# Twelve gathered value rows weighted by ScalarE and added by GpSimd during the second index decode, instead of by VectorE in the down phase

## The chip, the cores and the metric

One core of one Trainium2 chip runs the program. The metric is the device time of one execution in microseconds (us), taken as the median of the runs.

## The reference, cut to what matters

One decoder layer for 1024 prompt tokens and 8 sample tokens: a mixer (mLSTM and retention heads), then the PEER channel mixer, which is where the change lies:

```python
def peer_ffn(x, w_query, sub_keys, u_tab, v_tab):
    ...
    s1, i1 = lax.top_k(s[:, :, 0], PEER_TOPK)
    s2, i2 = lax.top_k(s[:, :, 1], PEER_TOPK)
    ...
    top_s, top_pos = lax.top_k(cand_s, PEER_TOPK)
    e_idx = jnp.take_along_axis(cand_i, top_pos, axis=-1)
    gate = jax.nn.softmax(top_s, axis=-1)
    ...
        a = jax.nn.gelu(jnp.einsum('thkd,td->thk', u_tab[eb], xb).astype(jnp.float32), approximate=False)
        return jnp.einsum('thk,thkd->td', (gb * a).astype(v_tab.dtype), v_tab[eb])
```

Each token picks 8 heads x 16 = 128 of 16384 experts, and its output is the sum of 128 rows of `peer_v` (1024 numbers each), each row times a weight: gate times gelu. Then comes a final norm.

## The kernel before, in words

The prompt tokens stand in 8 tiles of 128. For tiles 0 to 3 all experts are computed densely (matrix products over the whole table, with a weight of zero where an expert was not picked). For tiles 6 and 7 both the u side and the v side are fetched: one indirect DMA brings, for the 128 tokens of a tile, one row each (128 x 1024 f32, 512 KB, called a row here), and VectorE multiplies it by a weight per token and adds it into the tile's sum. Tiles 4 and 5 take their activations from the dense u side and fetch the v rows. Tiles 6 and 7 have 256 such v rows, tiles 4 and 5 another 256. Sums of tiles 6 and 7 are in `yt`, of tiles 4 and 5 in `y_late`.

The 256 rows of tiles 6 and 7 are added in three places: `K2_ADDS` = 168 in the second search stage, `TAIL` = 24 at the end of the stage that builds the gates, and the rest, `KEPT` = 64, in the down phase. The stages, each a block at whose end all engines wait for each other:

- **The first search stage** (from 752 us), with the first decode behind it. Here GpSimd computes `u_lo` (L1280), the one place where it does arithmetic on a 128x1024 tile.
- **The second search stage** ends at about 1905 us.
- **The second decode**, "d2", 1905 to 1975 us: `decode` (L1470 and on) turns the positions found by the search into expert indices and gates. It runs beside six u tiles. A u tile e is: SyncE loads the raw weights, ScalarE rounds them (`u_high`, L1275), VectorE subtracts (`u_low`, L1280), TensorE runs 48 products (`u_unit`, L1286 to L1288), ScalarE takes the gelu twice (`u_gelu`, L1329, one per half of the tokens), SyncE stores. VectorE's decode work is a chain of operations over `late` (L1550 to L1572), then for each of six token tiles 16 `SCALAR_TENSOR_TENSOR` into `oh` (L1580), for two of them also additions (L1597, L1601), then a chain of casts (L1610 to L1631). GpSimd has nothing to do here.
- **The gate stage**, 1975 to 2227 us: `g_p`, `gbuf` (L2048, L2077), with the last u tiles; GpSimd fetches 144 columns of activations (`PICKS`, L2004) and then the `TAIL` rows (L2013).
- **The down phase**, from 2245 us: 64 pairs of dense expert blocks. Per pair SyncE loads 2 MB into one of 4 slots (L134, L136, L138), ScalarE rounds `v_hi` twice (L2277) and `w_hi` (L2279), VectorE computes `wf` twice (L2325), `v_lo` twice (L2330) and `w_lo` (L2334), and TensorE runs 48 products of 512 columns (L2249 to L2254). Beside it GpSimd fetches `NADD` = 320 rows into a ring of 8 (L2204), and VectorE adds them (L2347). The order is written out by hand: behind pair n come the adds from `due(n)` to `due(n + 1)`:

```python
KEPT = NG - K2_ADDS - TAIL
NADD = KEPT + NG2
FROM = [1, 16, 62]
DONE = [0, KEPT, NADD]
```

so `KEPT` rows are spread evenly over pairs 1 to 15 and the 256 late rows over pairs 16 to 61. Between the rows GpSimd also fetches the last 112 columns of activations, called picks, two for every three rows (L2195), tied to the row's number. A `v_hi` of pair n waits until TensorE is done with pair n - 2; fetching row n waits until row n - 8 is added.

Of the kernel before, what the change touches and what calls it, by code (L numbers as in the profile page):

```python
# [11 lines left out]
F32R = mybir.dt.float32r  # L12
U32 = mybir.dt.uint32
# [3 lines left out]
ALU = mybir.AluOpType  # L17
ACT = mybir.ActivationFunctionType
AX = mybir.AxisListType

P = 128
D = 1024
ND = D // P
SEQ = 1024
NC = SEQ // P
NS = 8
T = SEQ + NS
# [4 lines left out]
PH, NK, TOPK = 8, 128, 16  # L32
SUB = 64
DENSE = 768
TG = DENSE // P
GT = NC - TG
NG = GT * P
NU = NG + NS
TV = 4
VD = TV * P  # L40
# [8 lines left out]
E_K1, E_D1, E_K2, E_D2 = 10, 4, 78 + NLATE, 6  # L49
E_GATES = 3 * NSUB  # L50
G0 = E_K1 + E_D1 + E_K2 + E_D2
K2_ADDS = 168
PICKS = 144
TAIL = 24
FULL, LATER, EARLY = range(3)
NJOB = NK + NLATE
# [11 lines left out]
def rows(t):  # L68

    return P if t < NC else NS  # L70
# [143 lines left out]
def mixer_stages(nc, A, O, own, up, sb, ps, sem, keep, expire, ident, x2_dram, hs_dram, twin, late, first_query):  # L214
# [27 lines left out]
    with ExitStack() as st, nc.Block() as block:  # L242
# [52 lines left out]
        row = [dm0[:, 0:D], gate[:, 1].rearrange("p t n -> p (t n)")[:, 0:D]]  # L295
        row_in = [sem(f"h_row_in{i}") for i in range(2)]
# [733 lines left out]
                wo_low(dve, j, wo_b)  # L1030

    old = expire()
    hn_hi = sb(up, "hn_hi", [P, ND, T], F32R, side="right")
    with nc.sbuf_tensor("hn_lo_r", [P, ND, T], F32R, side="right") as hn_lo:
        pass
    hn_low32 = sb(up, "hn_lo", [P, ND, T], side="right")
# [179 lines left out]
                            ALU.subtract).then_inc(first_query.lo_done, 1)  # L1216

    old[1].close()
    return hn_hi, hn_lo, hn_low32


def up_phase(nc, A, own, sb, ps, sem, ident, hn, x2_dram, hs_dram, g_dram, a_dram, a_late, ysb, yt, cols, idx, wt, gate_tok, picked, av, late,
             picks_dram, first_query, old):


    hn_hi, hn_lo, hn_low32 = hn
    ys = ysb[:NS, :]
    gates_late = cols[:, 3 * NG2:4 * NG2]
    u_raw = sb(own, "u_raw", [P, 2, ND, P])
# [124 lines left out]
    def tile_out(act, e):  # L1354
        if e + 2 < NJOB:
            u_high(act, e + 2, e + 2, (e + 2) // 3)
        if KINDS[e] == FULL:
            for g in range(2):
                u_gelu(act, e, g)
        else:  # L1360
            part_gelu(act, e, e, KINDS[e], early_stores(e) if KINDS[e] == EARLY else e // 2)
# [105 lines left out]
            for q in range(G):  # L1467
                ch.mark(v.max_index(place(q)[:, 8:16], best(q)[:, 8:16], crest[:r, q, :]))

    def decode(both, name, E0, E1, tiles, by_pe, by_tok, area):  # L1470


        ti, tops, posn, turned = both
        t0, n = tiles.start, len(tiles)
        with ExitStack() as st, nc.Block() as block:  # L1475
            K8 = PH * TOPK
            W = n * K8
            area = sb(st, name + "area", [P, 8 * W + VD]) if area is None else area
            ident_b = sb(st, name + "ident", [P, P], BF16)
            i1 = area[:, 0:2 * W].rearrange("p (t i h k) -> p t i h k", i=2, h=PH, k=TOPK)  # L1480
            ab = area[:, 2 * W:4 * W].rearrange("p (t i k) -> p t i k", i=2, k=K8)
            gt, slot, edge = (area[:, x * W:(x + 1) * W].rearrange("p (t k) -> p t k", k=K8) for x in (4, 6, 7))
            se = area[:, 5 * W:6 * W].rearrange("p (t h k) -> p t h k", h=PH, k=TOPK)
            left = area[:, 8 * W:8 * W + VD]
            ab_u = sb(st, name + "abu", [P, n, 2, K8], U32)
            oh = sb(st, name + "oh", [P, 2, TOPK, 2, K8], BF16)
            sm = sb(st, name + "sum", [P, n * PH, 2])
            e_tok = sb(st, name + "e_tok", [P, len(by_tok), 2, NK])
            NP3 = sum(rows(t) for t in by_pe)
            e3T = sb(st, name + "e3T", [P, 3, NP3])  # L1490
            idx_f = sb(st, name + "idxf", [P, 2 * NG2 + NS])
            pt = [ps(st, f"{name}t{i}") for i in range(2)]
            diff_done, exp_done, ident_done, oh_done, gt_done, t_done, t_out, chain = (
# [1 line left out]
            ORDER = [*by_pe, *by_tok]  # L1495
            PET = len(by_pe)
            AHEAD = 2

            @block.sync
            def _(sp):  # L1500
# [23 lines left out]
            @block.scalar  # L1524
            def _(act):
                nc.scalar.activation(ident_b[:, :], ident[:, :], ACT.Copy).then_inc(ident_done, 1)
                act.wait_ge(diff_done, 1)
                nc.scalar.activation(se[:, :, :, :], se[:, :, :, :], ACT.Exp).then_inc(exp_done, 1)
                for e in range(E0, E0 + AHEAD):
                    tile_out(act, e)  # L1530
                for i, t in enumerate(by_pe):
                    b, r = i % 2, rows(t)
                    act.wait_ge(t_done, i + 1)
                    nc.scalar.activation(e3T[:, :, i * P:i * P + r],
                                         pt[b][:, 0:3 * P].rearrange("p (q n) -> p q n", q=3)[:, :, 0:r],
                                         ACT.Copy).then_inc(t_out, 1)
                    tile_out(act, E0 + AHEAD + i)
                for e in range(E0 + AHEAD + PET, E1):
                    tile_out(act, e)

            @block.vector
            def _(dve):
                v = nc.vector
                ch = Chain(dve, chain)
                if NC in tiles:
# [13 lines left out]
                                      ti[:, :].rearrange("p t i h k -> p (t i h k)")))  # L1559
                ch.wait(ch.n)  # L1560
                a, b = ab[:, :, 0, :], ab[:, :, 1, :]
                ch.link(v.tensor_copy(ab[:, :, :, :].rearrange("p t i k -> p (t i k)"),
                                      ab_u[:, :, :, :].rearrange("p t i k -> p (t i k)")))
                ch.link(v.tensor_scalar(a, a, -1.0, 0.0, ALU.add, ALU.max))
                ch.link(v.scalar_tensor_tensor(a, b, -6.0, a, ALU.add, ALU.max))
                ch.link(v.scalar_tensor_tensor(a, slot[:, :, :], -48.0, a, ALU.add, ALU.max))
# [8 lines left out]
                for i, t in enumerate(ORDER):  # L1575
# [17 lines left out]
                    if i >= PET:  # L1593
# [5 lines left out]
                        q = i - PET  # L1599
                        kept, c = (gate_tok, (t - TG) * NK) if t >= TG else (gates_late, (t - TV) * NK)  # L1600
# [17 lines left out]
                else:  # L1618
                    ch.wait(ch.n)
                    dve.wait_ge(iota_in, 32)  # L1620
                    for q in range(len(by_tok)):
                        c = slice(q * NK, (q + 1) * NK)
# [10 lines left out]
    with ExitStack() as both:  # L1633
        ti = sb(both, "ti", [P, NT - TG, 2, PH, TOPK], U32)
# [109 lines left out]
    with ExitStack() as both:  # L1744
# [4 lines left out]
        with ExitStack() as st, nc.Block() as block:  # L1749
            E0 = E_K1 + E_D1  # L1750
# [218 lines left out]

        eb = sb(own, "e_half", [P, 2, VD], F16, side="right")  # L1970
        gp = sb(own, "gate_parts", [P, 2, VD], F16, side="right")
        decode((ti, tops, posn, None), "d2_", G0 - E_D2, G0, range(0, TG), list(range(TV)), list(range(TV, TG)), late)


    g_late = late[:, :].rearrange("p (a b) -> p a b", b=SUB)
    with ExitStack() as st, nc.Block() as block:
# [20 lines left out]
        @block.gpsimd  # L1997
        def _(pool):

            acts = a_late.rearrange("e p (t o) -> (e p t) o", o=1)  # L2000
            for p in range(2):
                pool.wait_ge(l_out[p], 16 * (G0 // 2))
            for c in range(PICKS):
                nc.gpsimd.indirect_dma_start(  # L2004
                    out=picked[:, c:c + 1], out_offset=None, in_=acts,
                    in_offset=bass.IndirectOffsetOnAxis(ap=cols[:, NG2 + c:NG2 + c + 1].bitcast(U32), axis=0)
                ).then_inc(act_in[c // SUB], 16)
            pool.wait_ge(saved[0], 16 * NJ + 16)
            for n in range(TAIL):
                if n >= RING:  # L2010
                    pool.wait_ge(tail_done, n - RING + 1)
                c = K2_ADDS + n
                nc.gpsimd.indirect_dma_start(  # L2013
                    out=tail_ring[:, n % RING, :], out_offset=None, in_=A["peer_v"],
                    in_offset=bass.IndirectOffsetOnAxis(ap=idx[:, c:c + 1], axis=0)).then_inc(tail_in[n % RING], 16)
# [79 lines left out]
        def _(dve):  # L2095
# [29 lines left out]
            for x, e in enumerate(range(R0 + 1, NJOB)):  # L2125
                u_low(dve, nc.vector, e, e)
                for n in range(TAIL * x // (NJOB - R0 - 1), TAIL * (x + 1) // (NJOB - R0 - 1)):
                    dve.wait_ge(tail_in[n % RING], 16 * (n // RING) + 16)
                    if n:
                        dve.wait_ge(tail_done, n)  # L2130
                    y, c = yt[:, (K2_ADDS + n) // NK, :], K2_ADDS + n
                    v.scalar_tensor_tensor(y, tail_ring[:, n % RING, :], wt[:, c:c + 1], y, ALU.mult,
                                           ALU.add).then_inc(tail_done, 1)

# [3 lines left out]
def down_phase(nc, A, O, own, sb, ps, sem, x2_dram, g_dram, a_dram, a_late, ys, yt, cols, idx, wt, picked, late):  # L2138
# [4 lines left out]
    NP = NK // 2  # L2143
    SLOTS = 4
    NQ = NP // SLOTS
    KEPT = NG - K2_ADDS - TAIL
    NADD = KEPT + NG2
    FROM = [1, 16, 62]
    DONE = [0, KEPT, NADD]
# [338 lines left out]
```

## Time and profile before

| | us |
|---|---|
| median of 3 runs | 3060.39 (3058.54 to 3060.48) |
| the profiled execution, whole | 3057.8 |
| its span, first to last instruction | 3056.0 |
| busy: TensorE (PE) | 2816.9 |
| busy: VectorE (DVE) | 2402.7 |
| busy: GpSimd (POOL) | 1334.7 |
| busy: ScalarE (ACT) | 850.5 |

The profile is of one execution; times in it are from the span's start. Busy time is an average over stages with different limits, so the stage's own rows have to be read. An instruction "waits" in a row where its engine stood idle just before it; the engine behind the arrow is the one whose signal came last.

### The profile page before, as it was taken

What the parts mean: (1) busy time and instruction counts of PE and PEld (TensorE: products, weight loads), DVE (VectorE), ACT (ScalarE), POOL (GpSimd) and SP (SyncE); (2) the same over time, 40 slices, a digit from 0 to 9 for tenths busy, and PEclk for the clock granted to TensorE, in tenths of its full rate; (3) what the DMA queues carried; (4) which work ended last, traced back from release to release, by engine and by line L of the source; (5) the groups of instructions that cost most, each with busy time, mean ns of one, the idle gap of its engine ahead of it and who ended that gap; (6) DMA issues with size and microseconds to landing.
All of it is one profiled execution on the core that took longest, in us unless ns stands there. A gap on an engine that the chain in (4) does not pass through costs nothing. (4 is left out here: it accounts for less than half of the span.)

```text
span 3056.0 us, 42913 instructions
## 1 busy us (share of the span) xinstructions
PE 2816.9 (92%) x15144; PEld 2442.0 (80%) x15144; DVE 2402.7 (79%) x5125; ACT 850.5 (28%) x1272; POOL 1334.7 (44%) x1088
## 2 busy tenths in 40 slices
PE   6999999988999999999999999899869988899997
PEld 4777777667998999999999997788658767677776
DVE  5676555543668989889779997999769888899998
ACT  4223333222321222222222222155322222222223
POOL 0000000000213656666446664177757687765551
PEclk9999999989999999999999999999989999999999
DMA  4111111123427999999889997279999999999994
GB/s 174 43 43 43 43 56 43 71 77 123 146 85 272 360 344 383 369 363 384 326 306 356 367 359 264 80 220 270 320 365 400 399 399 390 366 399 407 407 407 191
DMA packets 359877, 795.99 MB, mean 260 GB/s; under 512 B 34408, under 2 KB 165996, under 8 KB 357536
## 3 DMA queue, kind: packets, MB, share of 16 engines
q0 software_dynamic: 124832, 424.38, 36.4%
q1 hardware_dynamic: 168048, 331.75, 29.9%
q10 hardware_dynamic: 66832, 37.78, 4.2%
q8 instruction: 88, 1.44, 0.2%
q14 instruction: 77, 0.63, 0.1%
HBM read 695.62 MB, written 98.18 MB: 260 GB/s over the span
## 5 line engine op out<-in xcount | busy, mean ns | idle before, releaser
L1286 PE MATMUL u_p<-hn_hi,u_hi 128*128 128x384 f32 (+2 forms) x1856 | 626.9, 338 | 56.6 <-DVE u_lo L1280 30.7
L1287 PE MATMUL u_p<-hn_lo_r,u_hi 128*128 128x384 f32 (+2 forms) x1856 | 620.5, 334 | 0.0
L1288 PE MATMUL u_p<-hn_hi,u_lo 128*128 128x384 f32 (+2 forms) x1856 | 620.4, 334 | 0.0
L1791 POOL DMA_INDIRECT s_ring<-in_peer_u,row_idx x264 | 341.4, 1293 | 279.2 <-DVE s_dots L1922 152.3
L2249 PE MATMUL y_p<-v_hi,w_hi 128*128 128x512 f32 x1024 | 329.0, 403 | 89.5 <-DVE w_lo L2334 89.5
L1286 PEld LDWEIGHTS u_p<-hn_hi,u_hi 128*128 128x128 f32 x1856 | 352.7, 190 | 69.1 <-DVE u_lo L1280 35.6
L2204 POOL DMA_INDIRECT y_ring<-in_peer_v,late_cols x256 | 316.6, 1237 | 167.6 <-DVE y_late L2347 99.9
L2347 DVE SCALAR_TENSOR_TENSOR y_late<-y_ring,late_cols,y_late 128x1024 f32<-128x1024 f32 x256 | 329.1, 1286 | 52.1 <-DMA y_ring<-in_peer_v,late_cols 32.7
L1288 PEld LDWEIGHTS u_p<-hn_hi,u_lo 128*128 128x128 f32 x1856 | 352.7, 190 | 2.5
L1287 PEld LDWEIGHTS u_p<-hn_lo_r,u_hi 128*128 128x128 f32 x1856 | 352.7, 190 | 2.4
L1922 DVE CUSTOM_DVE_ANT_0 s_ring<-s_ring,yt 128x1024 f32<-128x1024 f32 x260 | 318.2, 1224 | 31.2 <-DVE s_dots L1922 2.2
L2251 PE MATMUL y_p<-v_lo,w_hi 128*128 128x512 f32 x1024 | 322.2, 396 | 0.0
L2254 PE MATMUL y_p<-v_hi,w_lo 128*128 128x512 f32 x1024 | 321.6, 396 | 0.0
L2249 PEld LDWEIGHTS y_p<-v_hi,w_hi 128*128 128x128 f32 x1024 | 194.3, 193 | 145.7 <-DVE w_lo L2334 83.0
L1791 POOL DMA_INDIRECT s_ring<-in_peer_v,row_idx x176 | 224.7, 1277 | 147.0 <-DVE yt L1929 100.9
L1329 ACT ACTIVATE act_tile<-u_p 128x384 f32<-128x384 f32 x196 | 95.9, 491 | 637.2 <-PE u_p L1288 618.8
L424 PE MATMUL pp<-late_r,xn_hi 128*128 128x512 f32 x512 | 221.4, 432 | 18.2 <-DMA ident<-in_ident 12.5
L2251 PEld LDWEIGHTS y_p<-v_lo,w_hi 128*128 128x128 f32 x1024 | 196.9, 192 | 42.5
L2254 PEld LDWEIGHTS y_p<-v_hi,w_lo 128*128 128x128 f32 x1024 | 196.4, 192 | 42.1
L1929 DVE SCALAR_TENSOR_TENSOR yt<-s_ring,row_weight,yt 128x1024 f32<-128x1024 f32 x168 | 215.5, 1283 | 14.9 <-DVE yt L1929 0.9
L2004 POOL DMA_INDIRECT late_cols<-late_act_scratch,late_cols x144 | 158.7, 1102 | 139.6 <-POOLq L1475 96.0
L425 PE MATMUL pp<-late_r,xn_hi 128*128 128x512 f32 x512 | 206.9, 404 | 0.0
(409 smaller groups left out, 5198.0 us busy)
## 6 DMA issues: line engine op xcount, KB each, us to landing
u_raw<-in_peer_ut SPq DMA_DIRECT2D x106, 512.0 KB, 7.0
act_scratch<-act_tile SPq DMA_DIRECT2D x128, 256.0 KB, 5.9
late<-in_peer_v SPq DMA_DIRECT2D x32, 1024.0 KB, 9.3
down_raw<-in_peer_v SPq DMA_DIRECT2D x32, 1024.0 KB, 9.3
hn_lo<-in_peer_ut SPq DMA_DIRECT2D x48, 512.0 KB
wp_raw<-in_w_heads SPq DMA_DIRECT2D x64, 256.0 KB, 3.5
late<-in_w_query SPq DMA_DIRECT2D x16, 1024.0 KB, 5.8
late_act_scratch<-act_tile SPq DMA_DIRECT2D x128, 128.0 KB, 6.6
```

The source lines that it names most:

```text
L424: mm(dst, xh[:, k, tok], wh[:, k, :], start=(k == 0), stop=False)
L1286: mm(b, uh[:, r % 3, k, :], hn_hi[:, k, t], start=(k == 0), stop=False)
L1287: mm(b, uh[:, r % 3, k, :], hn_lo[:, k, t], start=False, stop=False)
L1288: last = mm(b, ul[:, r % 3, k, :], hn_hi[:, k, t], start=False, stop=(k == ND - 1))
L1791: nc.gpsimd.indirect_dma_start(out=ring[:, s, :], out_offset=None, in_=src, in_offset=bass.IndirectOffsetOnAxis(ap=idx[:, column:column + ...
L1922: v.tensor_tensor_reduce(row, row, h, 1.0, 0.0, ALU.mult, ALU.add, dots[:, c:c + 1]).then_inc(dot_done, 1)
L1929: v.scalar_tensor_tensor(y, ring[:, n % RING, :], wt[:, n:n + 1], y, ALU.mult, ALU.add).then_inc(add_done, 1)
L2204: nc.gpsimd.indirect_dma_start(out=ring[:, n % RING, :], out_offset=None, in_=A["peer_v"], in_offset=bass.IndirectOffsetOnAxis(ap=at, axis ...
L2249: mm(py[t][i][:, :], wh[:, s, e, tok], vh[:, s, e, i * 512:(i + 1) * 512], start=a, stop=False)
L2251: mm(py[t][i][:, :], wh[:, s, e, tok], vl[:, s, e, i * 512:(i + 1) * 512], start=False, stop=False)
L2254: done = mm(py[t][i][:, :], wl[:, s, e, tok], vh[:, s, e, i * 512:(i + 1) * 512], start=False, stop=z)
L2347: v.scalar_tensor_tensor(into, ring[:, k % RING, :], weight, into, ALU.mult, ALU.add).then_inc(add_done, 1)
```

## The change

`decode` gets an argument `added`; the second decode is called with `MIDDLE` = 12. GpSimd fetches twelve rows (columns 168 to 179 of `idx`) into a ring of `RING2` = 4 buffers, ScalarE multiplies each in place by its weight (`weigh`, two rows behind each of the six u tiles), and GpSimd adds it into `yt`. The 24 rows of the tail start 12 columns later, and `KEPT` falls from 64 to 52 in the down phase. To make room for the ring, two tables of the decode lose their own buffers: `ab_u` now lies in the last quarter of `hn_hi`, whose late tokens are not read any more by then, and `e3T` at the end of the decode's area (`late` in the second decode).

```diff
@@ -51,6 +51,8 @@
 K2_ADDS = 168
 PICKS = 144
+MIDDLE = 12
+RING2 = 4
 TAIL = 24
...
@@ -1030,7 +1032,9 @@
-    hn_hi = sb(up, "hn_hi", [P, ND, T], F32R, side="right")
+    with nc.sbuf_tensor("hn_hi_r", [P, ND, T], F32R, side="right") as hn_hi:
+        pass
+    hn_high32 = sb(up, "hn_hi", [P, ND, T], side="right")
...
@@ -1475,19 +1479,19 @@
-            area = sb(st, name + "area", [P, 8 * W + VD]) if area is None else area
+            NP3 = sum(rows(t) for t in by_pe)
+            area = sb(st, name + "area", [P, 8 * W + VD + 3 * NP3]) if area is None else area
...
-            ab_u = sb(st, name + "abu", [P, n, 2, K8], U32)
+            ab_u = hn_high32[:, 0:n, DENSE:SEQ].bitcast(U32).rearrange("p t (i k) -> p t i k", i=2)
...
-            NP3 = sum(rows(t) for t in by_pe)
-            e3T = sb(st, name + "e3T", [P, 3, NP3])
+            e3T = area[:, 8 * W + VD:8 * W + VD + 3 * NP3].rearrange("p (q n) -> p q n", q=3)
...
@@ -1495,6 +1499,30 @@
+            fetched = sb(st, name + "rows", [P, RING2, D]) if added else None
+            fetched_in = [sem(f"{name}row_in{i}") for i in range(RING2)]
+            weighted, fetched_done = sem(name + "weighted"), sem(name + "added")
+
+            @block.gpsimd
+            def _(pool):
+
+                def fetch(n):
+                    if n >= added:
+                        return
+                    c = K2_ADDS + n
+                    nc.gpsimd.indirect_dma_start(
+                        out=fetched[:, n % RING2, :], out_offset=None, in_=A["peer_v"],
+                        in_offset=bass.IndirectOffsetOnAxis(ap=idx[:, c:c + 1], axis=0)
+                    ).then_inc(fetched_in[n % RING2], 16)
+
+                for n in range(RING2):
+                    fetch(n)
+                for n in range(added):
+                    y = yt[:, (K2_ADDS + n) // NK, :]
+                    pool.wait_ge(weighted, n + 1)
+                    nc.gpsimd.tensor_tensor(y, y, fetched[:, n % RING2, :], ALU.add).then_inc(fetched_done, 1)
+                    pool.wait_ge(fetched_done, n + 1)
+                    fetch(n + RING2)
...
@@ -1526,8 +1554,16 @@
+                def weigh(e):
+                    for n in range(added * (e - E0) // (E1 - E0), added * (e - E0 + 1) // (E1 - E0)):
+                        row, c = fetched[:, n % RING2, :], K2_ADDS + n
+                        act.wait_ge(fetched_in[n % RING2], 16 * (n // RING2) + 16)
+                        nc.scalar.activation(row, row, ACT.Copy, scale=wt[:, c:c + 1]).then_inc(weighted, 1)
+
                 for e in range(E0, E0 + AHEAD):
                     tile_out(act, e)
+                    weigh(e)
...
                     tile_out(act, E0 + AHEAD + i)
+                    weigh(E0 + AHEAD + i)
...
@@ -1969,7 +2007,7 @@
-        decode((ti, tops, posn, None), "d2_", G0 - E_D2, G0, range(0, TG), list(range(TV)), list(range(TV, TG)), late)
+        decode((ti, tops, posn, None), "d2_", G0 - E_D2, G0, range(0, TG), list(range(TV)), list(range(TV, TG)), late, MIDDLE)
...
@@ -2009,7 +2047,7 @@
-                c = K2_ADDS + n
+                c = K2_ADDS + MIDDLE + n
...
@@ -2143,7 +2182,7 @@
-    KEPT = NG - K2_ADDS - TAIL
+    KEPT = NG - K2_ADDS - MIDDLE - TAIL
```

TensorE's and SyncE's orders are the same before and after. Three places differ.

GpSimd, from the end of the second search stage into the second decode, after the change (`d_rows` is the new ring, `yt` the sums of tiles 6 and 7, `s_ring` the ring of the search stage); before, nothing stood between the search stage's last fetch and the gate stage:

```order
L1829 DMA s_ring<-in_peer_v,row_idx 128x1024 x176
L1787 UNCONDITIONAL_BRANCH
L1506 UNCONDITIONAL_BRANCH
L1513 DMA d_rows<-in_peer_v,row_idx 128x1024 x4
L1523 TENSOR_TENSOR yt<-yt,d_rows 128x1024
L1513 DMA d_rows<-in_peer_v,row_idx 128x1024
```

Four fetches go out at once; each later one (eight of them) stands behind an add, and the last four adds follow each other.

ScalarE in the second decode, behind its first two u tiles (`u_hi` is the rounded weight, `act_tile` the gelu's output, `d_t` the transposed indices), before:

```order
L1329 ACTIVATE act_tile<-u_p 128x384 x2
L1275 ACTIVATE u_hi<-hn_lo 128x1024
L1329 ACTIVATE act_tile<-u_p 128x384 x2
L1534 ACTIVATE d_e3T<-d_t 128x3x128
L1275 ACTIVATE u_hi<-u_raw 128x1024
```

and with the change:

```order
L1333 ACTIVATE act_tile<-u_p 128x384 x2
L1562 ACTIVATE d_rows<-d_rows,row_weight 128x1024 x2
L1279 ACTIVATE u_hi<-hn_lo 128x1024
L1333 ACTIVATE act_tile<-u_p 128x384 x2
L1562 ACTIVATE d_rows<-d_rows,row_weight 128x1024 x2
L1570 ACTIVATE late<-d_t 128x3x128
L1279 ACTIVATE u_hi<-u_raw 128x1024
```

Two weighings stand behind the second gelu of each tile, ahead of the next tile's rounding; the last two are the last thing ScalarE does in the stage.

VectorE in the down phase, pairs 1 to 3, before:

```order
L2334 TENSOR_TENSOR w_lo<-wf,w_hi 128x1024
L2347 SCALAR_TENSOR_TENSOR yt<-y_ring,row_weight,yt 128x1024 x4
L2325 TENSOR_TENSOR wf<-down_raw 128x512 x2
L2330 TENSOR_TENSOR v_lo<-down_raw,v_hi 128x1024 x2
L2334 TENSOR_TENSOR w_lo<-wf,w_hi 128x1024
```

and with the change:

```order
L2373 TENSOR_TENSOR w_lo<-wf,w_hi 128x1024
L2386 SCALAR_TENSOR_TENSOR yt<-y_ring,row_weight,yt 128x1024 x3
L2364 TENSOR_TENSOR wf<-down_raw 128x512 x2
L2369 TENSOR_TENSOR v_lo<-down_raw,v_hi 128x1024 x2
L2373 TENSOR_TENSOR w_lo<-wf,w_hi 128x1024
```

Over pairs 1 to 15 the adds fall from four or five a pair to three or four; from pair 16 on nothing moves.

## Rows read from the trace of the kernel before

**Rows 1.** The page: the span, and GpSimd's busy tenths in 40 slices of it
```profile
span 3056.0 us, 42913 instructions
...
POOL 0000000000213656666446664177757687765551
```

**Rows 2.** Busy time by stage: window and its length, engines, clock, DMA share, GB/s
```profile
1905.00:1975.00 70.00, 59.94 (x420) 58.72 (x420) 63.26 (x141) 17.27 (x26) 0.00 (x0) 0.96 0.25 79
1975.00:2227.00 252.00, 237.29 (x1744) 191.16 (x1744) 225.16 (x310) 111.79 (x184) 186.24 (x168) 0.96 0.84 265
2245.00:2440.00 195.00, 185.46 (x799) 152.90 (x800) 170.35 (x159) 54.36 (x54) 146.40 (x120) 0.96 1.03 398
2440.00:2690.00 250.00, 218.71 (x893) 175.36 (x892) 216.63 (x196) 56.62 (x56) 198.79 (x169) 0.93 1.01 385
2690.00:3005.00 315.00, 288.74 (x1229) 230.87 (x1228) 297.20 (x270) 76.83 (x75) 180.11 (x145) 0.99 1.03 404
```

**Rows 3.** Timeline of VectorE, the second decode: start, us, what, idle before
```profile
1916.25 0.96 DVE L1572 TENSOR_TENSOR late<-late 128x768 f32<-128x768 f32 x1
...
1918.39 5.45 DVE L1580 SCALAR_TENSOR_TENSOR d_oh<-late 128x256 bf16<-128x256 f32 x16
1923.75 0.95 DVE L1589 TENSOR_REDUCE d_sum<-late 128x48 f32<-128x768 f32 x1
1924.73 0.45 DVE L1590 RECIPROCAL d_sum<-d_sum 128x48 f32<-128x48 f32 x1
...
1973.67 0.43 DVE L1631 CAST gate_parts<-late 128x512 f16<-128x512 f32 x1
```

**Rows 4.** Who waited for whom, 1900 to 1980 us: total, times, longest
```profile
PE u_p L1286 <- DVE u_lo L1280: 4.5, 1, 4.5
...
DVE d_oh L1580 <- PE d_t L1519: 4.9, 3, 3.7
```

**Rows 5.** Timeline of GpSimd in the first search stage: its only arithmetic
```profile
757.27 4.74 POOL L1280 TENSOR_TENSOR u_lo<-u_raw,u_hi 128x1024 fp32r<-128x1024 f32 x2 [147.45 <-ACT u_hi L1275]
770.53 3.63 POOL L1280 TENSOR_TENSOR u_lo<-late_cols,u_hi 128x1024 fp32r<-128x1024 f32 x1 [8.51 <-ACT u_hi L1275]
...
858.06 3.55 POOL L1280 TENSOR_TENSOR u_lo<-late_cols,u_hi 128x1024 fp32r<-128x1024 f32 x1 [11.66 <-ACT u_hi L1275]
```

**Rows 6.** Timeline of VectorE in the same stage
```profile
857.07 2.29 DVE L1385 TENSOR_TENSOR late_r<-late,late_r 128x2048 fp32r<-128x2048 f32 x1 [4.73 <-ACT late_r L1381]
```

**Rows 7.** Timeline of ScalarE in the second decode
```profile
1914.46 1.05 ACT L1275 ACTIVATE u_hi<-hn_lo 128x1024 fp32r<-128x1024 f32 x1
...
1969.85 0.49 ACT L1329 ACTIVATE act_tile<-u_p 128x384 f32<-128x384 f32 x1 [3.71 <-PE u_p L1288]
```

**Rows 8.** Timeline of ScalarE in the down phase
```profile
2262.20 2.01 ACT L2277 ACTIVATE v_hi<-down_raw 128x1024 fp32r<-128x1024 f32 x2 [10.19 <-PE y_p L2254]
2273.08 2.01 ACT L2277 ACTIVATE v_hi<-down_raw 128x1024 fp32r<-128x1024 f32 x2 [7.92 <-PE y_p L2254]
...
2422.31 2.02 ACT L2277 ACTIVATE v_hi<-late 128x1024 fp32r<-128x1024 f32 x2 [6.51 <-PE y_p L2254]
```

**Rows 9.** Timeline of VectorE in the down phase
```profile
2265.93 1.21 DVE L2334 TENSOR_TENSOR w_lo<-wf,w_hi 128x1024 fp32r<-128x1024 f32 x1
...
2381.94 1.29 DVE L2325 TENSOR_TENSOR wf<-late 128x512 f32<-128x512 f32 x2 [9.19 <-DMA late<-gate_scratch]
...
2386.55 6.83 DVE L2347 SCALAR_TENSOR_TENSOR yt<-y_ring,row_weight,yt 128x1024 f32<-128x1024 f32 x5
...
2428.36 1.21 DVE L2334 TENSOR_TENSOR w_lo<-wf,w_hi 128x1024 fp32r<-128x1024 f32 x1
```

**Rows 10.** Groups of GpSimd's instructions by line, 2440 to 2690 us
```profile
L2204 POOL DMA_INDIRECT y_ring<-in_peer_v,late_cols x101 | 123.8, 1226 | 30.8 <-issue 27.7 <-DVE y_late L2347 3.1
L2195 POOL DMA_INDIRECT late_cols<-late_act_scratch,late_cols x68 | 76.4, 1124 | 20.7 <-issue 20.7
```

**Rows 11.** The same, 2690 to 3005 us
```profile
L2204 POOL DMA_INDIRECT y_ring<-in_peer_v,late_cols x144 | 179.6, 1248 | 133.5 <-DVE y_late L2347 96.8 <-issue 36.6
```

More of the change, by code:

```diff
@@ L1218, in mixer_stages @@
     old[1].close()
-    return hn_hi, hn_lo, hn_low32
+    return hn_hi, hn_lo, hn_high32, hn_low32
 def up_phase(nc, A, own, sb, ps, sem, ident, hn, x2_dram, hs_dram, g_dram, a_dram, a_late, ysb, yt, cols, idx, wt, gate_tok, picked, av, late,
              picks_dram, first_query, old):
-    hn_hi, hn_lo, hn_low32 = hn
+    hn_hi, hn_lo, hn_high32, hn_low32 = hn
     ys = ysb[:NS, :]
@@ L1468, in run, with decode @@
                 ch.mark(v.max_index(place(q)[:, 8:16], best(q)[:, 8:16], crest[:r, q, :]))
-    def decode(both, name, E0, E1, tiles, by_pe, by_tok, area):
+    def decode(both, name, E0, E1, tiles, by_pe, by_tok, area, added=0):
         ti, tops, posn, turned = both
@@ L1537, in _ @@
                     tile_out(act, E0 + AHEAD + i)
+                    weigh(E0 + AHEAD + i)
                 for e in range(E0 + AHEAD + PET, E1):
                     tile_out(act, e)
+                    weigh(e)
             @block.vector
@@ L1561, in _ @@
                 a, b = ab[:, :, 0, :], ab[:, :, 1, :]
-                ch.link(v.tensor_copy(ab[:, :, :, :].rearrange("p t i k -> p (t i k)"),
-                                      ab_u[:, :, :, :].rearrange("p t i k -> p (t i k)")))
+                ch.link(v.tensor_copy(ab[:, :, :, :].rearrange("p t i k -> p t (i k)"),
+                                      ab_u[:, :, :, :].rearrange("p t i k -> p t (i k)")))
                 ch.link(v.tensor_scalar(a, a, -1.0, 0.0, ALU.add, ALU.max))
@@ L2130, in _ @@
                         dve.wait_ge(tail_done, n)
-                    y, c = yt[:, (K2_ADDS + n) // NK, :], K2_ADDS + n
+                    c = K2_ADDS + MIDDLE + n
+                    y = yt[:, c // NK, :]
                     v.scalar_tensor_tensor(y, tail_ring[:, n % RING, :], wt[:, c:c + 1], y, ALU.mult,
```

## The prediction

> **What bounds the kernel now.** I read the page first, then the busy time by stage, then inside two stages the timelines and the table of waits. GpSimd does nothing in the second decode: its digits have a gap of one slice there [rows 1], and the stage's row shows 0.00 us of it, 17.27 of 70.00 us on ScalarE and a DMA share of 0.25 [rows 2]. That is the room the change wants to use. But VectorE is busy for 63.26 of the 70.00 us and TensorE for 59.94. Both set the stage's length by turns: TensorE waits once, 4.5 us, for `u_lo`, and VectorE waits 4.9 us in all for TensorE [rows 4]. VectorE's casts end last, at 1973.67 + 0.43 = 1974.1 us [rows 3]. So nothing that slows VectorE by more than about 5 us stays hidden in this stage.
>
> The down phase has three stretches. In the first (2245 to 2440) the DMA share is 1.03 at 398 GB/s, yet TensorE is busy for 185 of 195 us and sets the pace [rows 2]: `v_hi` waits for it every time, 10.88 us apart [rows 8]. In the second (to 2690) GpSimd is the bound: 101 rows and 68 picks with their issue gaps take 123.8 + 76.4 + 27.7 + 20.7 = 248.6 of 250 us, and it waits for an add only 3.1 us [rows 10]. In the third GpSimd waits 96.8 us for VectorE [rows 11], which is busy for 297 of 315 us [rows 2]; VectorE bounds it.
>
> **The second decode: what is added.** Twelve fetches, 6.3 MB. At a DMA share of 0.25 [rows 2] they hide; if they did not, 6.3 MB at 398 GB/s would be 15.8 us of transfers beside a 70 us stage. Twelve weighings on ScalarE, two behind each tile's second gelu. I price one as the rounding of the same 128x1024 f32 tile, 1.05 us [rows 7], 12.6 us in all on an engine that is idle for 52 of 70 us. They delay the next rounding by 2.1 us; it is used by `u_low` much later (the one at 1914.46 [rows 7] only behind the third group of one-hots), so I cost them at nothing. If a fetched row were late, ScalarE would stand in front of that rounding; this is the third rival. The moved tables `ab_u` and `e3T` keep the same operations on the same engines with the same lengths: nothing.
>
> Twelve adds on GpSimd. The trace has one model, its subtraction on the same shape: two in 4.74 us, 2.37 each, while VectorE is idle [rows 5]. Beside VectorE it is longer: the one at 858.06 takes 3.55 us. VectorE's subtraction of two SBUF tensors runs from 857.07 to 859.36 [rows 6], so they overlap for 1.30 us, and GpSimd is 1.18 us late: it made no headway in the overlap, and VectorE took no notice. The case at 770.53 is alike, 3.63 us. So these two kinds of work exclude each other in time. In the second decode nearly all of VectorE's work is of that kind: 96 operations on `oh` with two SBUF inputs, in groups of 5.45 us [rows 3], `u_lo`, the additions.
>
> The Trainium skill (SBUF — State Buffer, "SBUF: two separate sides") says that the port pair the two engines share is an exclusive lock, held for the whole instruction by whoever starts first, against a VectorE operation with two SBUF inputs. The trace agrees for VectorE first (1.18 us of delay for 1.30 of overlap); no row shows GpSimd first, and by this rule VectorE would then stand still for up to an add's 2.37 us.
>
> Whoever goes first, the times add up. GpSimd needs 12 x 2.37 = 28.4 us of the shared time. VectorE leaves free its 4.9 us of waiting [rows 4], and its reduction and reciprocal with one input, 0.95 + 0.45 us [rows 3]: 6.3 us. The rest, 28.4 - 6.3 = 22.1 us, lengthens VectorE's path and so the stage. **Bounds:** at best the adds cost VectorE nothing. Even then the last two stand behind the last gelu: it ends at 1969.85 + 0.49 = 1970.3 [rows 7], the first weighing at 1971.4, two adds at 1976.1, and the stage ends 2.0 us later than 1974.1. At worst nothing is hidden: +28.4 us. I take +22, since the only overlap that the trace shows was paid for in full.
>
> The gate stage moves as a whole; its tail has the same 24 rows, so nothing changes in it.
>
> **The down phase: what is removed.** Twelve adds, all in pairs 1 to 15. On VectorE: five take 6.83 us [rows 9], 1.37 each, 16.4 us together. On the DMA queues: 12 x 0.524 MB at 398 GB/s [rows 2], 15.8 us. Neither is gained in full, because TensorE is the next bound. `v_hi` of pair 2 starts at 2262.20, that of pair 3 at 2273.08, 10.88 us later, and it always waits for TensorE. At that pace pair 16 would come at 2262.20 + 14 x 10.88 = 2414.5; it comes at 2422.31 [rows 8]. The 7.8 us are lost around one place, where VectorE waits 9.19 us for a late load of the gates [rows 9]. With ten percent and more of the traffic gone (per pair 2.10 + 3.47 x 0.524 = 3.9 MB, 9.8 us at 398 GB/s, below TensorE's 10.88) I expect that wait to go. VectorE then runs as far ahead as TensorE's buffers let it: in pair 2 `w_lo` starts 3.73 us behind `v_hi` [rows 8, 9], so in pair 16 at 2418.2 instead of 2428.36. **Gain: 10.1 us.** VectorE itself could do it: three or four adds and its own five operations take under 10 us a pair.
>
> **What comes back.** The picks are tied to the row's number, so with twelve rows fewer ahead of them, the slow stretch, in which GpSimd is the bound, covers twelve more of the late rows. A row costs 250 / 101 = 2.48 us there and 315 / 144 = 2.19 us behind it [rows 2, 10, 11]: 12 x 0.29 = 3.5 us. Net gain of the down phase: 6.6 us. **Bounds:** at least TensorE's 7.8 less 3.5 = 4.3 us; at most VectorE's full 16.4.
>
> **The sum.** The profiled execution took 3057.8 us, 3056.0 of it the span [rows 1]. 3057.8 + 22.1 - 6.6 = 3073.3. It was 2.6 us under the median of the runs shown, 3060.39, so the median goes to 3075.9; I say 3075.
>
> **The rivals.**
>
> *The adds run free beside VectorE* (small operations of 128x256 may leave the port open between them, or a multiply-compare with a broadcast input may not hold it). For it: VectorE did not slow in the one kind of overlap shown; against: GpSimd did, by the whole overlap. Then the decode costs 2.0 us and the down phase gives 6.6 to 16.4: 3060.4 + 2.0 - 6.6 = 3055.8, down to 3046. This is the case on the other side: it becomes faster by over 0.2% (6 us, about what a measurement of this kernel can tell from no change) once the down phase gives over 8.1 us. By the skill's rule above it would not happen.
>
> *The down phase gives all of the DMA's 15.8 us.* For it: a DMA share of 1.03 in two of three stretches, which makes every byte look like time. Against: TensorE's steady 10.88 us. Then 3060.4 + 22.1 - 15.8 = 3066.7, at the edge of what can be told; with a decode a few us cheaper it is no change.
>
> *VectorE's stream never lets go.* Its 16 operations in a row follow each other without a wait. If GpSimd never gets in between, in the stage it has only the 6.3 us, under three adds; the ring of four does not turn, ScalarE stands at the third tile's weighing with the rounding of a weight behind it, and TensorE stops until the adds catch up. Then nothing is hidden, 28.4 us, and some of the fetches show besides; I estimate +31: 3060.4 + 31 - 6.6 = 3085. For it: in [rows 5, 6] it was GpSimd that waited.
>
> That the change does not do what it says I leave out: the order of instructions shows all of it.
>
> **How the numbers follow.** Forecast 0.50 (3067 to 3083), of which 0.05 falls within 0.2% if an add holds the port for less than its 2.37 us; adds run free 0.23, 0.14 of it faster and 0.09 within; full DMA gain 0.15, 0.08 within and 0.07 slower; stream never lets go 0.12, slower. Faster 0.14, within 0.2% 0.22, slower 0.64. The range goes from 3052, inside the free case, to 3085, inside the last; what lies outside is about 0.15.
>
> **What would show it.** Right: the second decode lasts some 92 us instead of 70; single adds on GpSimd show 3 us and more, or VectorE's groups on `oh` show 7 to 10 us instead of 5.45; TensorE has gaps of several us between its tiles there. In the down phase the 9.19 us wait is gone, `w_lo` of pair 16 comes about 173 us behind the phase's start instead of 183, the picks end later relative to the pairs. Wrong: groups of 5.45 us beside adds of 2.37, and a decode of 72 us, or a down phase that is shorter by over 10 us.

## The result, and the profile after

| | before | with the change |
|---|---|---|
| median | 3059.47 us (4 runs, 3055.59 to 3060.48) | 3079.88 us (4 runs, 3075.17 to 3083.42) |
| ratio | | 1.0063, 95% interval 1.0045 to 1.0082 |
| the profiled execution, whole | 3057.8 us | 3079.95 us |
| its span | 3056.0 us | 3078.2 us |
| second decode, first to last work of VectorE | 68.9 us | 93.2 us |
| down phase, first to last `w_lo` | 776.9 us | 774.4 us |

The change makes the kernel slower, by 14 to 25 us. In the two profiled executions the spans differ by 22.2 us: 24.3 more in the second decode, 2.5 less in the down phase, 0.4 from an earlier stage.

The page of the changed kernel, its span and GpSimd's busy tenths (the gap of [rows 1], the 26th digit, is filled: 6 instead of 1):

```profile
span 3078.2 us, 42917 instructions
...
POOL 0000000000213656666456664677747787775551
```

Busy time by stage, changed kernel, the windows moved with the stages ([rows 2] has the columns):

```profile
1905.00:1999.00 94.00, 61.71 (x420) 60.33 (x420) 92.44 (x141) 29.61 (x38) 64.19 (x24) 0.86 0.40 126
1999.00:2251.00 252.00, 236.32 (x1744) 190.40 (x1744) 225.37 (x310) 111.80 (x184) 186.07 (x168) 0.97 0.84 265
2269.00:2464.00 195.00, 189.74 (x827) 156.94 (x828) 163.97 (x155) 55.35 (x56) 138.45 (x106) 0.97 1.03 398
2464.00:2740.00 276.00, 237.81 (x977) 191.03 (x977) 233.12 (x211) 60.61 (x60) 220.59 (x182) 0.94 0.98 365
```

In the decode TensorE has the same 420 products and nearly the same busy time as in [rows 2], in 94 us instead of 70. VectorE has the same 141 instructions, but is shown busy for 92.44 us instead of 63.26: it gained no work, its instructions became longer. TensorE's mean granted clock in the stage fell from 0.96 to 0.86, with 32 us of idle time there instead of 10. That is no second cause of the longer stage: VectorE never waited for TensorE in it. The gate stage behind it is the same.

VectorE's timeline in the second decode of the changed kernel, against [rows 3]:

```profile
1917.68 3.33 DVE L1284 TENSOR_TENSOR u_lo<-u_raw,u_hi 128x1024 fp32r<-128x1024 f32 x1
1920.93 8.28 DVE L1618 SCALAR_TENSOR_TENSOR d_oh<-late 128x256 bf16<-128x256 f32 x16
...
1932.61 10.55 DVE L1618 SCALAR_TENSOR_TENSOR d_oh<-late 128x256 bf16<-128x256 f32 x16
...
1944.22 5.44 DVE L1618 SCALAR_TENSOR_TENSOR d_oh<-late 128x256 bf16<-128x256 f32 x16
...
1962.71 6.84 DVE L1635 TENSOR_TENSOR d_oh<-d_oh 128x2048 bf16<-128x2048 bf16 x3
...
1969.92 3.06 DVE L1640 COPY late_cols<-late 128x128 f32<-128x128 f32 x1
...
1974.04 17.52 DVE L1618 SCALAR_TENSOR_TENSOR d_oh<-late 128x256 bf16<-128x256 f32 x16
...
1998.33 0.43 DVE L1669 CAST gate_parts<-late 128x512 f16<-128x512 f32 x1
```

The first `u_lo` of the same stage in the kernel before:

```profile
1917.24 1.23 DVE L1280 TENSOR_TENSOR u_lo<-u_raw,u_hi 128x1024 fp32r<-128x1024 f32 x1
```

And GpSimd's timeline in the changed kernel, its adds beside VectorE's work:

```profile
1917.58 2.35 POOL L1523 TENSOR_TENSOR yt<-yt,d_rows 128x1024 f32<-128x1024 f32 x1 [5.27 <-ACT d_rows L1562]
...
1932.72 2.59 POOL L1523 TENSOR_TENSOR yt<-yt,d_rows 128x1024 f32<-128x1024 f32 x1 [7.06 <-ACT d_rows L1562]
...
1936.78 2.41 POOL L1523 TENSOR_TENSOR yt<-yt,d_rows 128x1024 f32<-128x1024 f32 x1
...
1943.07 21.86 POOL L1523 TENSOR_TENSOR yt<-yt,d_rows 128x1024 f32<-128x1024 f32 x1 [2.44 <-ACT d_rows L1562]
...
1978.79 9.81 POOL L1523 TENSOR_TENSOR yt<-yt,d_rows 128x1024 f32<-128x1024 f32 x4
```

Read them together. The first add starts 0.10 us before `u_lo` and runs its normal 2.35 us; `u_lo` takes 3.33 us instead of 1.23. GpSimd was first, and VectorE stood. The adds at 1932.72 and 1936.78 fall into one group on `oh`: 10.55 us instead of 5.45, 5.1 more for two adds. The fifth add shows the other side: it starts at 1943.07, three `u_lo` and three groups on `oh` go by on VectorE at their normal length, and the add ends after 21.86 us, beside the first operation (L1635) for which VectorE had to wait for its own result. Another add lies in the rest of the three L1635 (6.84 us instead of 2.41). The next, 2.40 us from 1970.49 on, lies in a `COPY` with a single input, which takes 3.06 us instead of 0.22. By then the ring of four is behind, and ScalarE waits in front of its weighings. The table of waits of the same stage:

```profile
ACT d_rows L1562 <- DMA d_rows<-in_peer_v,row_idx: 13.3, 4, 5.6
...
PE u_p L1290 <- DVE u_lo L1284: 5.1, 1, 5.1
```

The last five adds all fall into the last group on `oh`: 17.52 us instead of 5.45.

The account closes: VectorE's instructions take 29.2 us longer in all (92.44 against 63.26), and the 4.9 us in which it waited for TensorE [rows 4] are gone, 29.2 - 4.9 = 24.3.

The down phase. Three `w_lo` of the kernel before (pairs 0, 38, 63) that [rows 9] does not have, on VectorE's timeline:

```profile
2248.27 1.22 DVE L2334 TENSOR_TENSOR w_lo<-wf,w_hi 128x1024 fp32r<-128x1024 f32 x1
...
2722.98 1.21 DVE L2334 TENSOR_TENSOR w_lo<-wf,w_hi 128x1024 fp32r<-128x1024 f32 x1
...
3025.15 1.22 DVE L2334 TENSOR_TENSOR w_lo<-wf,w_hi 128x1024 fp32r<-128x1024 f32 x1
```

and of the changed kernel pairs 0, 16, 38 and 63:

```profile
2272.89 1.22 DVE L2373 TENSOR_TENSOR w_lo<-wf,w_hi 128x1024 fp32r<-128x1024 f32 x1
...
2443.38 1.22 DVE L2373 TENSOR_TENSOR w_lo<-wf,w_hi 128x1024 fp32r<-128x1024 f32 x1
...
2747.63 1.21 DVE L2373 TENSOR_TENSOR w_lo<-wf,w_hi 128x1024 fp32r<-128x1024 f32 x1
...
3047.30 1.22 DVE L2373 TENSOR_TENSOR w_lo<-wf,w_hi 128x1024 fp32r<-128x1024 f32 x1
```

Counted from pair 0, pair 16 comes after 170.5 us instead of 180.1, 9.6 earlier; pair 38 after 474.7 us in both; pair 63 after 774.4 instead of 776.9. The first stretch gains, the middle takes it back. GpSimd's groups in the middle, 2464 to 2740 us:

```profile
L2243 POOL DMA_INDIRECT y_ring<-in_peer_v,late_cols x109 | 131.4, 1205 | 33.2 <-issue 30.8 <-DVE y_late L2386 2.4
L2234 POOL DMA_INDIRECT late_cols<-late_act_scratch,late_cols x73 | 89.2, 1223 | 22.2 <-issue 22.2
```

131.4 + 89.2 + 33.2 + 22.2 = 276 of 276 us: the bound of [rows 10], for longer. In the first stretch, on the other hand, GpSimd now has time to spare: it waits for VectorE's adds 26.0 us, against 13.8 in the kernel before (row of the waits, 2269 to 2464 us):

```profile
POOL y_ring L2243 <- DVE yt L2386: 26.0, 10, 4.3
```

### The profile page after: what moved, and what is told of

Same layout as the page of the kernel before. It is cut to its first block and busy times, and to the rows that moved or that the text cites. A ratio compares the mean times of both kernels' runs of the same rounds, so it can differ in the third digit from the quotient of the medians.

```text
span 3078.2 us, 42917 instructions
## 1 busy us (share of the span) xinstructions
PE 2822.0 (92%) x15144; PEld 2444.2 (79%) x15144; DVE 2417.3 (79%) x5113; ACT 860.9 (28%) x1284; POOL 1396.8 (45%) x1100
## 5 line engine op out<-in xcount | busy, mean ns | idle before, releaser
L1290 PE MATMUL u_p<-hn_hi_r,u_hi 128*128 128x384 f32 (+2 forms) x1856 | 627.1, 338 | 55.5 <-DVE u_lo L1284 33.1
L1292 PE MATMUL u_p<-hn_hi_r,u_lo 128*128 128x384 f32 (+2 forms) x1856 | 620.1, 334 | 0.0
L1290 PEld LDWEIGHTS u_p<-hn_hi_r,u_hi 128*128 128x128 f32 x1856 | 352.6, 190 | 68.9 <-DVE u_lo L1284 39.6
L1292 PEld LDWEIGHTS u_p<-hn_hi_r,u_lo 128*128 128x128 f32 x1856 | 352.8, 190 | 2.5
```

Of the source, the lines that this page charges most:

```text
L1290: mm(b, uh[:, r % 3, k, :], hn_hi[:, k, t], start=(k == 0), stop=False)
L1292: last = mm(b, ul[:, r % 3, k, :], hn_hi[:, k, t], start=False, stop=(k == ND - 1))
```

## The experiments

The runs below were made on two chips, 1 to 4 on one and 5 to 8 on the other, each beside the kernel before, with medians of 3052.20 and 3052.08 us for it. Ratios are to that kernel, with their 95% intervals; differences given in us are worked out from the ratios. The length of a stage is read from one execution of each kernel. The second decode of the runs in which nothing is added to it (1, 4, 5, 6, 7) took 67.6 to 70.2 us, so a difference of 1 or 2 us in one decode can't be told from nothing.

**1. The down phase alone.**

```diff
-        decode((ti, tops, posn, None), "d2_", ..., late, MIDDLE)
+        decode((ti, tops, posn, None), "d2_", ..., late)
```

> The changed kernel without the twelve rows in the second decode: nothing fetched, weighed or added there, so the twelve rows are left out of the output; the down phase keeps its 52 instead of 64 rows. It measures the down phase's share alone. Theory (the decode costs 24.3 us, the down phase gives 2.5 net, since the stretch bound by GpSimd takes back what the first stretch gains): decode 69 us as before, time 2 to 4 us under the kernel before. Rival (the down phase gives more, but the late decode had shifted something in it): 8 us or more under it.

Measured: 3046.11 us, ratio 0.9988 (0.9974 to 1.0001), some 4 us less, and the interval holds no difference too. The decode has its old length (68.9 us). The down phase takes 765.5 us in the profiled execution, 11.4 less than in the profile of the kernel before. That is more than the first theory allowed, but this execution was the fastest of ten (3034.51 us). Over all ten the gain is small, as the theory has it, and the loss is in the decode.

**2. Fetches and weighings, no adds.**

```diff
                     pool.wait_ge(weighted, n + 1)
-                    nc.gpsimd.tensor_tensor(y, y, fetched[:, n % RING2, :], ALU.add).then_inc(fetched_done, 1)
-                    pool.wait_ge(fetched_done, n + 1)
                     fetch(n + RING2)
```

> The changed kernel with the twelve fetches and ScalarE's weighings in the second decode, but without GpSimd's adds (the rows are left out of the output). Theory of the shared port: fetches and weighings are hidden, the decode ends within 2 us of before, VectorE's groups on oh take 5.45 us, time 1 to 4 us under the kernel before. Rival (the twelve transfers or ScalarE's delayed roundings cost it): the decode stays longer by 8 us or more.

Measured: 3045.91 us, ratio 0.9984 (0.9964 to 1.0005); the decode takes 70.1 us. All 96 operations on `oh`, by line:

```profile
L1615 DVE SCALAR_TENSOR_TENSOR d_oh<-late 128x256 bf16<-128x256 f32 x96 | 32.8, 425 | 6.0 <-PE d_t L1544 6.0
```

32.8 us, against 52.7 in the changed kernel. With twelve transfers and twelve weighings the decode is 1.2 us longer than before, within what untouched decodes differ by. The adds cost the rest.

One of GpSimd's fetches stands here as an add did in the changed kernel. Its row, and the next row of VectorE that shows idle time:

```profile
1934.90 9.65 POOL L1513 DMA_INDIRECT d_rows<-in_peer_v,row_idx  x1 [12.21 <-ACT d_rows L1559]
...
1945.35 5.46 DVE L1615 SCALAR_TENSOR_TENSOR d_oh<-late 128x256 bf16<-128x256 f32 x16 [1.61 <-PE d_t L1544]
```

The issue of this fetch takes 9.65 us; the other eleven of the stage take 0.9 to 2.0. It ends at 1944.55, within the 1.61 us in which VectorE is idle.

**3. Adds without ScalarE.**

```diff
-                    pool.wait_ge(weighted, n + 1)
+                    pool.wait_ge(fetched_in[n % RING2], 16 * (n // RING2) + 16)
...
-                    for n in range(added * (e - E0) // (E1 - E0), added * (e - E0 + 1) // (E1 - E0)):
+                    for n in range(0):
```

> The changed kernel with the twelve adds on GpSimd, but unweighted and without ScalarE: each add waits for its row alone (the output lacks these weights). Theory of the shared port: GpSimd's 28.4 us and VectorE's work on two SBUF inputs still exclude each other, the decode is 15 to 24 us longer than before, VectorE's groups beside an add are stretched by about 2.37 us per add, or an add stands for a whole run of groups; time 13 to 22 us over the kernel before. Rival (the decode is longer because ScalarE stood for late rows with TensorE's rounding behind it, 13.3 us of waits): that cannot happen here, so the decode is at most 8 us longer.

Measured: 3072.52 us, ratio 1.0079 (1.0052 to 1.0106); the decode takes 93.5 us, as long as in the changed kernel, though ScalarE has nothing to do with it. GpSimd's timeline, the first row and the last row of its adds:

```profile
1904.61 2.42 POOL L1523 TENSOR_TENSOR yt<-yt,d_rows 128x1024 f32<-128x1024 f32 x1
...
1935.59 9.81 POOL L1523 TENSOR_TENSOR yt<-yt,d_rows 128x1024 f32<-128x1024 f32 x4
```

and VectorE's operations beside the first add, the group on `oh` that lies under adds five to eleven, and the two operations beside the twelfth:

```profile
1904.80 2.65 DVE L1605 TENSOR_SCALAR late<-late 128x768 f32<-128x768 f32 x1
...
1919.29 23.90 DVE L1618 SCALAR_TENSOR_TENSOR d_oh<-late 128x256 bf16<-128x256 f32 x16
1943.11 0.94 DVE L1627 TENSOR_REDUCE d_sum<-late 128x48 f32<-128x768 f32 x1
1944.08 0.45 DVE L1628 RECIPROCAL d_sum<-d_sum 128x48 f32<-128x48 f32 x1
```

Here the adds all ran at their free length (2.34 to 2.42 us) and were done 47.5 us into the stage's 93.5; 18.45 us of VectorE's 23.90 are standing still. The rows also show which operations have to stand. A `TENSOR_SCALAR` with a single input took 2.65 us instead of 0.56, so a second input is not needed for it; the reduction and the reciprocal, also with one input, kept their length under the last add. In the changed kernel VectorE and GpSimd each stood in turn. The order is different, the length of the stage the same to 0.3 us: what counts is the sum of both. The waits of ScalarE for late rows are a consequence and not the cause.

**4. The picks moved ahead** (on top of run 1).

```diff
-                while c < min(NG2, PICKS + (n - RING + 1) * 2 // 3):
+                while c < min(NG2, PICKS + min(n - RING + 1, KEPT) + max(n - RING + 1 - KEPT, 0) // 2):
```

> As the first of these (twelve rows left out), and in the down phase one pick per row while the 52 rows of tile 7 are fetched, and one per two rows after, instead of two per three throughout. Theory (the gain of the first stretch is taken back because the picks are tied to the row's number and GpSimd bounds the middle): GpSimd has 26 us of waits in the first stretch to put picks into, the middle takes about 2.3 us a row instead of 2.5, and the time falls 8 to 14 us further, to 10 to 16 us under the kernel before. Rival (the middle is bound by the DMA queues at a share of 0.98 to 1.03): moving picks changes nothing there, within 3 us of the first run.

Measured: 3031.30 us, ratio 0.9946 (0.9927 to 0.9965): 16 us under the kernel before, and some 13 under run 1, still without the twelve rows. Pair 16 comes after 170.7 us as in the other kernels with 52 rows, pair 38 after 452.1 us instead of 462.5 to 474.7 in the other kernels with 52 rows. The middle was bound by GpSimd's instructions and not by the DMA queues, and the picks decide how long.

**5. The twelve rows where VectorE idles.** At the end of the second search stage VectorE waits for the samples' products. The row of the kernel before:

```profile
1903.63 1.28 DVE L1967 TENSOR_TENSOR ys<-s_q,ys 8x512 f32<-8x512 f32 x2 [19.07 <-issue]
```

The edit puts the rows there, through eight buffers in `late` that nothing reads by then (three fetches ahead of the last three rows of that stage, one ahead of the third sample row, eight behind them), and takes them out of the decode. The part on VectorE:

```diff
                 se.ch.wait(se.ch.n)
+                for n in range(MIDDLE):
+                    c = K2_ADDS + n
+                    y = yt[:, c // NK, :]
+                    dve.wait_ge(spare_in[n % SPARE], 16 * (n // SPARE) + 16)
+                    dve.wait_ge(add_done, K2_ADDS)
+                    if n:
+                        dve.wait_ge(spare_done, n)
+                    v.scalar_tensor_tensor(y, spare(n), wt[:, c:c + 1], y, ALU.mult, ALU.add).then_inc(spare_done, 1)
                 dve.wait_ge(y_done, 1)
```

> The twelve rows are all computed, but at the end of the second search stage: GpSimd fetches them into eight free buffers of late, VectorE multiplies and adds them in the 19 us in which it waits there for the samples' products; nothing is added in the decode, the down phase has its 52 rows. Theory (a place where VectorE idles costs nothing, one where it works costs the whole add): 12 x 1.37 = 16.4 us fit into 19 us, the stage grows by 0 to 3 us, the time is 0 to 6 us under the kernel before. Rival (the fetches delay the samples' rows, on which the stage's end hangs): the stage grows by 6 us or more and the time is over that of the kernel before.

Measured: 3045.93 us, ratio 0.9975 (0.9961 to 0.9990). VectorE's timeline:

```profile
1878.58 16.88 DVE L2034 SCALAR_TENSOR_TENSOR yt<-late,row_weight,yt 128x1024 f32<-128x1024 f32 x12
...
1899.10 1.28 DVE L2038 TENSOR_TENSOR ys<-s_q,ys 8x512 f32<-8x512 f32 x2 [3.63 <-PE s_q L1934]
```

All twelve adds in 16.88 us, and VectorE still waits 3.63 us for TensorE behind them. Adds and wait together are 20.5 us, where the wait alone is 19.1 to 20.6 us in the kernels without them. The adds are free here; what is left is the down phase's small gain, 8 us by the ratio.

**6. The same with the picks moved ahead.** Both edits above.

> The same with the picks moved ahead as in the fourth run. Theory: the two edits add, 12 to 19 us under the kernel before, the fastest complete version. Rival (the gain of the earlier picks was the left-out rows' in disguise): within 6 us of the kernel before.

Measured: 3032.45 us, ratio 0.9940 (0.9916 to 0.9964), about 18 us under the kernel before, with the whole computation done. It is faster than both kernels, and it has run 4's gain with the rows put back.

**7. The kernel before with the picks moved ahead.** The one line of run 4, in the kernel before.

> The kernel before with only the picks moved ahead (one per row during its 64 rows of tile 7, then one per two rows). Theory: GpSimd has no waits in the first stretch of the kernel before (2.95 us per row and pick times 4.27 rows a pair is 12.6 us, over TensorE's 10.88), so the first stretch becomes longer by some 10 to 20 us and the middle shorter by about as much: within 6 us of the kernel before, so the twelve rows fewer are needed for the gain. Rival (the order of the picks alone makes the gain): 12 us or more under it.

Measured: 3052.14 us, ratio 1.0001 (0.9985 to 1.0018). Pair 16 comes after 191.8 us, 11.7 later than in the profile of the kernel before, pair 38 after 475.2. Over the first stretch, 2240 to 2435 us, VectorE waits for its rows 31.3 us, against 10.0 in the kernel before (2245 to 2440 us):

```profile
DVE yt L2347 <- DMA y_ring<-in_peer_v,row_idx: 31.3, 24, 2.7
```

What the middle is spared the first stretch pays. (The expectation said that GpSimd has no waits in the first stretch of the kernel before; it has 13.8 us, 12.0 of them at one place. The stretch became longer all the same.) Only the twelve rows fewer make room for the picks, and only the picks make use of the room: apart the two edits give 0 (run 7) and about 4 to 8 us (runs 1 and 5), together 16 to 18 (runs 4 and 6).

**8. The decode's twelve rows on VectorE itself.** On top of the changed kernel; GpSimd only fetches them, and ScalarE has no part.

```diff
                         u_low(dve, nc.vector, E0 + i + 2, E0 + i + 2)
+                    for m in range(added * i // len(ORDER), added * (i + 1) // len(ORDER)):
...
+                        v.scalar_tensor_tensor(y, fetched[:, m % RING2, :], wt[:, c:c + 1], y, ALU.mult,
+                                               ALU.add).then_inc(fetched_done, 1)
```

> The changed kernel, but the twelve rows of the second decode are multiplied and added by VectorE itself (1.37 us each, two behind each token tile), with no ScalarE and no GpSimd arithmetic. Theory: VectorE's path grows by 16.4 us less its 4.9 us of waiting, so the decode is 11 to 14 us longer than before instead of 24, and the time is 10 to 14 us under that of the changed kernel: the two helpers cost VectorE more than the work they took. Rival (the decode's length comes from TensorE's and ScalarE's side): the decode is as long as in the changed kernel, within 3 us.

Measured: 3058.96 us, ratio 1.0020 (1.0005 to 1.0035); the decode takes 79.2 us, 10.3 more than before instead of 24.3. Two of its rows:

```profile
1922.75 2.67 DVE L1647 SCALAR_TENSOR_TENSOR yt<-d_rows,row_weight,yt 128x1024 f32<-128x1024 f32 x2
1925.35 5.45 DVE L1616 SCALAR_TENSOR_TENSOR d_oh<-late 128x256 bf16<-128x256 f32 x16
```

Doing the work costs VectorE less (1.3 us a row, multiplication included) than standing aside for GpSimd's add (2.4 us a row). The decode grew by 0.7 us less than the least that I had expected.

The down phases side by side, `w_lo` of pairs 16, 38 and 63 in us behind that of pair 0, one execution each:

| kernel | `KEPT` | pair 16 | pair 38 | pair 63 |
|---|---|---|---|---|
| before | 64 | 180.1 | 474.7 | 776.9 |
| changed | 52 | 170.5 | 474.7 | 774.4 |
| run 1 | 52 | 171.1 | 462.5 | 765.5 |
| run 2 | 52 | 170.1 | 470.6 | 772.8 |
| run 3 | 52 | 170.7 | 470.1 | 771.4 |
| run 5 | 52 | 171.1 | 466.1 | 768.4 |
| run 8 | 52 | 170.7 | 471.8 | 774.0 |
| run 4, picks ahead | 52 | 170.7 | 452.1 | 755.9 |
| run 6, picks ahead | 52 | 171.1 | 453.6 | 757.6 |
| run 7, picks ahead | 64 | 191.8 | 475.2 | 779.1 |

## Why the prediction was right

**The decode** (+22.1 expected, +24.3 measured). The step that carried it, the addition of GpSimd's 28.4 us and VectorE's own time less what VectorE leaves free, holds; runs 2 and 3 show it from both sides (70.1 us without the adds, 93.5 with them alone, without the weighings). The operations on `oh` took 52.7 us instead of 32.7. An add took 2.35 to 2.42 us where it was not held up; 2.37 was assumed. Of the 6.3 us that I let the adds hide in, the 4.9 us of VectorE's waits were used. The 1.4 us of the reduction and the reciprocal were not, because no add fell there; run 3, where one did, shows that they are free. What I left out is that some operations with one input are not free, the `COPY` and the `TENSOR_SCALAR` above. It changed little, since VectorE had enough of either kind to stand in. The sign at TensorE came too: 32 us of idle time in the stage instead of 10.

**Who goes first.** I left this open between the forecast and the third rival, and both happened within one stage: VectorE stood for the first four adds, then GpSimd for all but its own 2.4 of 21.86 us, then VectorE for the other seven. So the third rival's mechanism, that GpSimd never gets in between, was seen for one add of twelve. Its price did not come with it: I let the stand-off add ScalarE's and the fetches' time on top (31 us), but the stage came out no longer than in run 3, where GpSimd was never held up. That the forecast did not have to say who goes first is the strength of adding the times; that a stand-off of 20 us cost nothing more was luck as far as I know.

**The weighings and fetches** (nothing expected): 1.2 us in run 2, which can't be told from nothing. One weighing took 1.14 us, I had taken 1.05.

**The down phase, first stretch** (10.1 us expected, 9.6 measured, 9.4 on the average of the six kernels with 52 rows and picks unmoved). The 9.19 us wait for the gates [rows 9] is gone, and TensorE's 10.88 us a pair is the bound as argued: pairs 2 to 16 are 10.88 us apart in the changed kernel. The DMA share stayed at 1.03 and did not decide, so the second rival falls. One reading of mine was wrong: `v_hi` did not always wait for TensorE. Near the late gates it waited twice for a late load (row of the waits, 2245 to 2440 us, kernel before):

```profile
ACT v_hi L2277 <- DMA late<-in_peer_v: 15.2, 2, 12.5
```

It is the same place, and this wait is gone too in the changed kernel. Whether fewer transfers or fewer adds removed it was not tried apart. (The traffic falls from 4.34 to 3.92 MB a pair, by just under ten percent and not "ten percent and more"; nothing hangs on it.)

**What comes back** (3.5 us expected, 7.1 in the changed kernel's profile). The mechanism is the one forecast; run 4 shows it by taking it away. The size differs between executions: over the six such kernels pair 63 comes after 771.1 us on the average, 5.8 us under the one profile of the kernel before, so 9.4 - 5.8 = 3.6 us came back. The spread, 765.5 to 774.4, comes with the length of GpSimd's instructions: between pairs 16 and 38 the 200 fetches of rows and picks take 1.15 us each in run 1 and 1.21 in the changed kernel, 11.7 us in all, and the stretch is 12.9 us shorter. What makes them longer in one execution was not tried.

**The sum**: +15.5 us forecast on the profiled execution, +22.2 there, and 14 to 25 by the ratio. In this execution the step furthest off is the down phase's net gain: 6.6 forecast with 4.3 as the least, 2.5 measured. Over the six kernels it is 5.8, so that miss is for the most part the execution and not the reasoning. The decode's 2.2 us too few came again in run 3 (24.6 us longer). The first rival (adds beside VectorE for nothing), which held most of the chance on the other side, is shown wrong by run 3.

Left open: why GpSimd's fifth add stood for 21.86 us while others were let in within 0.2 us of their start, in groups of the same kind. It is one add in one profile; the fetch of 9.65 us in run 2, which also ended only when VectorE paused, is the nearest to a second case.

## What to carry to other kernels

Before work is given to GpSimd beside VectorE, add their times instead of laying them side by side, when VectorE's operations have two SBUF inputs or are of a kind that was seen to stand here (`TENSOR_SCALAR` and `COPY` on f32). On VectorE itself the work may be the cheaper of the two. Look for stretches in which the receiving engine waits (here 19 us at a stage's end) rather than for an engine with a low busy share. And when a phase is relieved, ask which bound stands next in each of its stretches: twelve rows fewer gave 4 to 8 us until the work that bounded the next stretch, the picks, was moved into the room they left.

## What the runs showed of the hardware

GpSimd's add and VectorE's two-input operations exclude each other in both directions: 2.35 us for GpSimd and 3.33 instead of 1.23 for VectorE with GpSimd first, nothing on VectorE and up to 21.86 us on GpSimd with VectorE first. Two kinds with one input stood as well: `TENSOR_SCALAR` on f32 (2.65 us instead of 0.56, run 3) and `COPY` on f32 (3.06 instead of 0.22, the changed kernel). `TENSOR_REDUCE` and `RECIPROCAL` did not (0.94 and 0.45 us under an add, run 3). I had not expected that a stream of 51 short VectorE instructions without idle time between them can keep GpSimd out for some 19.5 us (the changed kernel), nor that GpSimd, coming back 1.5 us after an add and in the end at once, keeps a group of 16 from finishing for 18 us (run 3). The Trainium skill (SBUF — State Buffer, "SBUF: two separate sides") has the exclusive lock, and both directions now agree with it; that one side can keep it over many instructions is seen only in these runs.
